# The first mixer of a two-block transformer: low parts on VectorE alone, paired attention scores, a gate with its features in partitions, and a new order

### What is the reference?

```python
proj = rms_norm(h, norm_mix_pre) @ w_in      # 1024 x 2832
dq, dk, dv, dz, db, da, aq, ak, av = split(proj)   # 4 x 512, 8, 8, 512, 128, 128
# gated DeltaNet, 4 heads of 128, forwards and backwards, in chunks of 64
q, k, v = split(silu(depthwise_conv5(concat(dq, dk, dv))))
q, k = l2_norm(q) * 128 ** -0.5, l2_norm(k)
beta, g = sigmoid(db), -exp(a_log) * softplus(da + dt_bias)
o = scan(forwards) + scan(backwards)  # per chunk: a triangular inverse, then a state S
o_dn = rms_norm(o, dn_out_norm) * silu(dz)
# grouped attention, 8 query and 2 key heads of 64, no mask
aq, ak = axial_rope(rms_norm(aq)) * 64 ** -0.5, axial_rope(rms_norm(ak))
o_at = softmax(aq @ ak.T) @ av
h = h + rms_norm(concat(o_dn, o_at) @ w_out)
```

### What was edited?

- **Low parts.** `shares` gives GpSimd no half of the first mixer: VectorE makes all low parts. The decay masks (`gates`), the squares and the scaling of k and of the attention's rows leave GpSimd too; it keeps powers, `MT0` and some of `meta` and `scan`.
- **Squares on ScalarE.** `ktok` makes k's sums of squares by 12 activations with a summed read-out (four heads for each of three token tiles); `kv`, `q` and `qp` square there too. The writes of k and of the attention's rows get a second activation from the same bank.
- **Rotation of both axes at once.** `rotate` does the two axes and all heads of a token tile in one instruction each, the two tiles in turn: 12 instructions for q, 12 for k. q's reciprocal norm is no longer multiplied into q: `gqa` takes it as the scale of the exponential.
- **Gate with features in partitions.** `z` uses `up`: four halves `z.0` to `z.3`, one for each head, with silu straight into `ZT`; the norm's weight is now a column (`ONW`). `z.2` and `z.3` move into `STAGE_2`, behind the scan. The product with the gate is made after the output has been turned (`on`, i >= 5).
- **Unscaled probabilities, scores in pairs.** A score step makes two heads of one token tile, whose operands lie in partitions 0 to 63 and 64 to 127, one maximum over both, and two exponentials. Probabilities are turned unscaled; the value product takes them as weights, and all eight heads of a token tile share bank 7; one reciprocal and one product (`("o", c)`) scale them all. `gt` (`gqa_turn`) then turns the result.
- **Taps of two blocks in turn.** VectorE takes the taps of `conv.i-1` and `conv.i` alternately, both behind `conv.i`.
- **Order.** `conv.4` and `conv.5` stand before `inv.2` and `inv.3`; `vtok.0` stands right behind `conv.7` and `silu.1`; the load of the post-norm's row (`load_row`) waits for `mx_lo[1, 3]`.

The diff, cut to its core (after the lists, `gqa` of TensorE, `ktok` of ScalarE, `conv` of VectorE, `rows` of GpSimd):

```diff
 STAGE_1 = steps_of(
     "ba gates.0 conv.0 conv.1 gates.1 conv.2 gates.2 conv.3 gates.3 silu.0 kv.0 kv.1 ktok.0 ktok.1 kv.2 kv.3 start.0 start.1 "
-    "meta.0 q.0 q.1 inv.0 meta.1 q.2 inv.1 q.3 q.4 rows.0 z.0 solve z.1 z.2 z.3 z.4 inv.2 inv.3 meta.2 conv.4 inv.4 conv.5 "
-    "inv.5 meta.3 conv.6 inv.6 rows.1 conv.7 silu.1 inv.7 meta.4 conv.8 inv.8 vtok.0 conv.9 inv.9 vtok.1 vtok.2 rows.2 "
-    "meta.5 conv.10 inv.10 meta.6 rows.3 conv.11 silu.2 inv.11 in.0 in.1 inv.12 gqa.0 qp.0 inv.13 gqa.1 qp.1 inv.14 gqa.2 "
-    "qp.2 gqa.3")
+    "meta.0 q.0 q.1 inv.0 meta.1 inv.1 q.2 q.3 q.4 rows.0 z.0 solve z.1 conv.4 inv.2 conv.5 inv.3 meta.2 inv.4 conv.6 inv.5 "
+    "meta.3 conv.7 inv.6 silu.1 vtok.0 rows.1 inv.7 meta.4 conv.8 inv.8 rows.2 conv.9 inv.9 vtok.1 vtok.2 inv.10 conv.10 "
+    "meta.5 inv.11 conv.11 inv.12 meta.6 silu.2 in.0 inv.13 in.1 gqa.0 inv.14 qp.0 gqa.1 qp.1 gqa.2 qp.2 gqa.3")
 STAGE_2 = steps_of(
-    " ".join(f"scan.0.{i} gqa.{2 * i + 4} scan.1.{i} gqa.{2 * i + 5}" for i in range(8)) +
-    " on.0 og.4 on.1 og.5 on.2 og.6 on.3 og.7 on.4 on.5 on.6")
+    " ".join(f"scan.0.{i} gqa.{2 * i + 4} scan.1.{i} gqa.{2 * i + 5}" for i in range(8)).replace("gqa.19", "gt") +
+    " on.0 z.2 on.1 z.3 on.2 og.4 on.3 og.5 on.4 og.6 on.5 og.7 on.6")
...
-        shares = [(half_of(("up", 2, 0, 0)) + AHEAD, 2), (half_of(("aqkv", 0)) + AHEAD, 0),
+        shares = [(half_of(("up", 2, 0, 0)) + AHEAD, 0), (half_of(("aqkv", 0)) + AHEAD, 0),
...
                 if r == 1:
-                    sp.wait_ge(*on_o["z", 1])
+                    sp.wait_ge(*mx_lo[1, 3])
...
             def gqa(i):
+                if i < 16 and i % 2 == 0:
...
+                    for s in range(2):
+                        hp = slice(64 * s, 64 * s + 64)
+                        ins = e.matmul(PS[:, 4 + s, 0:272], QTG[hp, h // 2, 128 * c:128 * c + 128], KTG[hp, h // 4, :], start=True, stop=True)
...
+                if 2 <= i < 18:
+                    j = i - 2
...
+                    pe.wait_ge(*gq_a["e", j])
+                    pe.wait_ge(*emptied[6])
                     for kt in range(2):
+                        e.transpose(PS[:, 6, 128 * kt:128 * kt + 128], p[:, 128 * kt:128 * kt + 128], idn)
...
+                    emptied[6] = gq_a["m", j]
+                if i >= 3:
...
+                    pe.wait_ge(*gq_a["m", j])
+                    pe.wait_ge(*emptied[7])
+                    e.matmul(w, PT[j % 2][:, 0, :], KVS[:, 0, v], start=True, stop=False)
...
             def ktok(i):
...
+                    for h in range(4):
...
+                        act(junk[:, h, :], x[:, h, :], ACT.Square, acc=SSK[0:tn, c, h:h + 1]).then_inc(*kt_a.step(("s", c, h)))
+                    act(KTOK[:, c, :, :] if c < 2 else KMT[0:16], x, ACT.Copy).then_inc(*kt_a.step(c))
...
             def conv(i):
                 ahead(HALF_CONV[i])
+                if i % 2 == 0:
+                    return
                 for n, j in enumerate(TAPS):
+                    for k in (i - 1, i):
...
+                        dv.wait_ge(*(cv_v[k, TAPS[n - 1]] if n else cv_2[k]))
...
             def rows(i):
                 if i == 0:
+                    po.wait_ge(*gr_v["k0"])
+                    power(RKA, RKA, nh_of(RKA), gr_o.step("rk"))
                     power(RQ, RQ, nh_of(RQ), gr_o.step("rq"))
```

More of the change, by code:

```diff
@@ L1056, in on, with gqa_turn @@
+            def gqa_turn():
+                for j in range(4):
+                    pe.wait_ge(*emptied[4 + j])
+                    for c in range(2):
+                        pe.wait_ge(*gq_v["o", c])
+                        ins = e.transpose(PS[:, 4 + j, 128 * c:128 * c + 128], GO[:, c, 128 * j:128 * j + 128], idn)
+                    emptied[4 + j] = mg_lo[4 + j]
+                ins.then_inc(*gq_p.step("g"))
             def on(i):
@@ L1071, in _ @@
                                solve=solve, qp=qp, **{"in": gqa_in}))
-            in_order(STAGE_2, dict(scan=scan, gqa=gqa, on=on, og=og))
+            in_order(STAGE_2, dict(scan=scan, gqa=gqa, gt=gqa_turn, z=z, on=on, og=og))
             for k in range(2):
@@ L1470, in on, with qp @@
             def on(i):
+                if i == 1:
+                    ac.wait_ge(*sc_v[0]["o", 1])
+                    for h in range(4):
+                        act(ON[1][:, h, :], O[1][:, h, :], ACT.Square, acc=SO[:, 1, h:h + 1]).then_inc(*on_a.step(h))
                 if i >= 5:
                     for h in (2 * i - 10, 2 * i - 9):
-                        ac.wait_ge(*on_p[h])
-                        act(MH[:, h, :], PS[:, h, 0:256], ACT.Copy).then_inc(*mx_hi.step((1, h)))
-            in_order(STAGE_1, dict(gqa=gqa, ba=ba, gates=gates, conv=conv, silu=silu, kv=kv, q=q, z=z, ktok=ktok, start=start, inv=inv, meta=meta,
+                        ac.wait_ge(*on_v["y", h])
+                        ac.wait_ge(*prep["cols"])
+                        act(MH[:, h, :], ZT[:, h, :], ACT.Copy, scale=ONW).then_inc(*mx_hi.step((1, h)))
+            def qp(i):
+                if i == 0:
+                    ac.wait_ge(*cv_s[3])
+                    ac.wait_ge(*gr_v["k", 1, "s2"])
+                    act(QSQ, CV[:, 0:4, 16:272], ACT.Square).then_inc(qp_a, 1)
+            in_order(STAGE_1, dict(gqa=gqa, qp=qp, ba=ba, gates=gates, conv=conv, silu=silu, kv=kv, q=q, z=z, ktok=ktok, start=start, inv=inv, meta=meta,
                                **{"in": gqa_in}))
-            in_order(STAGE_2, dict(scan=scan, gqa=gqa, on=on, og=og))
+            in_order(STAGE_2, dict(scan=scan, gqa=gqa, gt=gqa_turn, z=z, on=on, og=og))
             for k in range(3):
@@ L1594, in _ @@
             between(6)
-        def rope_parts(x, c, nh):
-            parts = []
-            for ax in range(2):
-                xa = x.rearrange("p h (a s f) -> p h a s f", a=2, s=2)[:, :, ax, :, :]
-                f = slice(32 * c + 16 * ax, 32 * c + 16 * ax + 16)
-                parts.append((xa[:, :, 0, :], xa[:, :, 1, :], bc(C["cos"][:, f], nh, 1), bc(C["sin"][:, f], nh, 1)))
-            return parts
-        hf = lambda x, nh: x[:, 0:16 * nh].rearrange("p (h f) -> p h f", h=nh)
         @block.vector
@@ L1719, in gates @@
                     dv.wait_ge(s_cst, 16)
-                    for j in (1, 3):
+                    for j in range(4):
                         d, c = DECAYS[j]
```

500 lines of the change are left out of this document (221 added, 279 removed).

### What does the profiler show before the change?

How to read it: one execution, slowest core, us unless ns; L and a number is a source line. 1 busy time by engine, 2 the same in 40 slices (tenths; PEclk the granted TensorE clock), 3 DMA queues, 4 the chain that set the end, 5 groups by cost and what they waited for, 6 DMA issues and landing times.

```text
span 1155.4 us, 17635 instructions
## 1 busy us (share of the span) xinstructions
PE 1085.7 (94%) x7367; PEld 971.7 (84%) x7367; DVE 649.2 (56%) x923; ACT 555.2 (48%) x907; POOL 244.6 (21%) x200
## 2 busy tenths in 40 slices
PE   6988998997999999999879999999999999999998
PEld 4877985666999998888757999999899868999997
DVE  4677863464655555446786555555634436555554
ACT  5543332224544445655435444444676656444443
POOL 2454431043000000586542000000332220000000
PEclk8988995898999999999889999999999999999999
DMA  7323210014565565443233655555444324665551
GB/s 253 111 73 110 74 37 1 1 39 144 160 205 185 180 204 176 149 149 110 107 107 105 192 196 175 193 183 187 141 130 144 109 75 133 193 204 183 184 181 73
DMA packets 113951, 160.47 MB, mean 139 GB/s; under 512 B 3776, under 2 KB 97088, under 8 KB 113872
## 3 DMA queue, kind: packets, MB, share of 16 engines
q1 hardware_dynamic: 113872, 159.35, 42.6%
HBM read 158.29 MB, written 1.05 MB: 138 GB/s over the span
## 4 chain that ended last, share of the span: by engine, by line
PE 79%; DVE 10%; ACT 4%; issue 3%; POOL 3%; DMA 0%; SPq 0%; DVEq 0%; POOLq 0%; ACTq 0%
PE PS L584 22%; PE PS L586 21%; PE PS L585 21%; ACT SCR L1226 3%; POOL SM L2133 1%; PE PS L611 1%; DVE SCR L2058 1%; PE PS L826 1%; PE PS L1187 1%; PE PS L1028 1%; POOL WL L2129 1%; DVE H L1665 1%; DVE SCR L1739 1%; PE PS L1210 1%; PE PS L978 1%
## 5 line engine op out<-in xcount | busy, mean ns | idle before, releaser
L1226 ACT ACTIVATE WH<-RAW 128x1024 fp32r<-128x1024 f32 (+1 forms) x291 | 304.0, 1054 | 240.0 <-PE PS L586 239.7
L1618 DVE TENSOR_TENSOR WL<-RAW,WH 128x1024 fp32r<-128x1024 f32 x226 | 283.1, 1260 | 220.0 <-ACT WH L1226 220.0
L584 PE MATMUL PS<-UH,WH 128*128 128x256 f32 (+2 forms) x1128 | 320.3, 284 | 3.5 <-POOL WL L2129 3.4
L586 PE MATMUL PS<-UH,WL 128*128 128x256 f32 (+2 forms) x1128 | 319.8, 284 | 0.0
L585 PE MATMUL PS<-UL,WH 128*128 128x256 f32 (+2 forms) x1128 | 319.7, 283 | 0.0
L584 PEld LDWEIGHTS PS<-UH,WH 128*128 128x128 f32 (+1 forms) x1128 | 213.6, 189 | 6.3 <-POOL WL L2129 3.5
L585 PEld LDWEIGHTS PS<-UL,WH 128*128 128x128 f32 (+1 forms) x1128 | 213.0, 189 | 1.8
L586 PEld LDWEIGHTS PS<-UH,WL 128*128 128x128 f32 (+1 forms) x1128 | 213.8, 190 | 0.6
L2129 POOL TENSOR_TENSOR WL<-RAW,WH 128x1024 fp32r<-128x1024 f32 (+1 forms) x65 | 155.1, 2397 | 194.1 <-ACT WH L1226 194.1
L584 PE MATMUL PS<-WH,MH 128*128 128x512 f32 (+1 forms) x464 | 178.7, 385 | 5.3 <-DVE ML L2064 3.0
L585 PE MATMUL PS<-WL,MH 128*128 128x512 f32 (+1 forms) x464 | 175.9, 379 | 0.0
(11 more groups left out here) (286 smaller groups left out, 1283.8 us busy)
## 6 DMA issues: line engine op xcount, KB each, us to landing
RAW<-in_gu SPq DMA_DIRECT2D x44, 1024.0 KB, 5.1
RAW<-in_dn SPq DMA_DIRECT2D x22, 1024.0 KB, 4.8
RAW<-in_w_up SPq DMA_DIRECT2D x16, 1024.0 KB, 5.8
RAW<-in_w_down SPq DMA_DIRECT2D x16, 1024.0 KB, 4.9
RAW<-in_a_qkv SPq DMA_DIRECT2D x12, 1024.0 KB, 5.1
RAW<-in_w_in SPq DMA_DIRECT2D x11, 1024.0 KB, 5.2
RAW<-in_kv_w SPq DMA_DIRECT2D x8, 1024.0 KB, 5.3
RAW<-in_w_out SPq DMA_DIRECT2D x4, 1024.0 KB, 4.9
```

What stands on the lines that cost most here:

```text
L584: e.matmul(o, lh, rh, start=start, stop=False)
L586: return e.matmul(o, ll, rh, start=False, stop=stop)
L1226: return e.activation(o, i, func, bias=bias, scale=scale, accum_out=acc)
L1618: e.tensor_tensor(half_view(WL, n_), half_src(n_), half_view(WH, n_).bitcast(F32), SUB).then_inc(s_lo_dve, 1)
```

### How fast was the old version?

| | |
|---|---|
| three runs | 1154.0, 1157.95, 1157.96 us |
| median | 1157.95 us |
| the profiled execution: own time, span | 1157.22 us, 1155.4 us |
| TensorE busy | 1085.7 us (94% of the span) |
| VectorE, ScalarE, GpSimd busy | 649.2, 555.2, 244.6 us |
| mean granted TensorE clock | 0.964 of full |
| the first mixer, from `ba`'s matmul to the end of the output projection | 19.85 to 278.96 us |

### Faster or slower?

The edit saved 2.3% of the run time.

The changed kernel takes 1129.37 us (median of four runs, 1128.02 to 1132.7), the kernel before 1156.76 beside it; the ratio is 0.9771, between 0.9742 and 0.9800. That is 27 us, where the forecast was 18. The profiled execution took 1129.53 us, its span 1127.7.

A forecast was written before the change was run, and what follows sets the result against it. The prediction took TensorE as the bound, 79% of the chain that ended last. Its four pieces summed -10.6 + 1.9 - 6.0 - 3.1 = -17.8 to 1139.4 us profiled, 1140 for the median, range 1126 to 1156.

The forecast's parts named there:

- Piece 1: Up to the start of `inv.4`: 105.2 to 94.6 us, by an earlier start and a shorter VectorE chain.
- lock rule: Shared VectorE-GpSimd port, loser waits: would hold VectorE some 3 us beside q's norm power, giving 1143; left out.
- Piece 2: From `inv.4` to the first scan: 78.6 to 80.5 us, 1.9 worse, with new waits at `vtok.0` and `qp.2`.
- elsewhere: Between `inv.4` and the first scan: 1.0 us added for places not named.
- Piece 3: The scan: 62 to 56 us, made of 47 at full clock and 9 for half clock.
- A: The forecast itself: 1140 us, own range 1133 to 1149, scan clock 0.85 or less; chance 0.45.
- B: Rival: TensorE's clock is full in the scan, as the earlier 5.6 us pause goes; 1130 us, chance 0.20.
- D: Rival: clock lost before the scan doesn't return in the whole of it; 1166 us, chance 0.08.
- Piece 4: The output: 33.3 to 30.2 us, with `z.2` and `z.3` covering two waits for GpSimd's gate product, 5.5 in all.
- the 0.6 us of cover: In the output: VectorE's norm product must be done about 14.4 us in, TensorE comes at 15.0.
- C: Rival: VectorE bounds stage 1, each pair of conv blocks makes a wait, 11 us lost; 1151 us, chance 0.17.
- E: Rival: score pairs in two halves of the rows don't overlap, banks hold values back; +4.8, 1145 us, chance 0.10.

The follow-up runs named there:

- low_back: Changed kernel with GpSimd making every second low part of the first mixer again; 1144.77 us.
- warm_pause: Changed kernel with ten 128x128 identity products, results unused, laid into TensorE's pause before `qp.2`; 1122.71 us.
- copies_first: Changed kernel with ScalarE's two copies of turned probabilities ahead of the next exponentials, so `qp.2`'s bank is free sooner; 1127.86 us.
- gate_early: Changed kernel with `z.2` and `z.3` behind `z.1`, ahead of the inverses, instead of behind the scan; 1126.06 us.
- no_pauses_busy_10: Changed kernel with `z.2`, `z.3` early, taps of `conv.4`, `conv.5` behind `meta.2`, `inv.7` before `vtok.0`, rotation behind `conv.8`, ten identity products before `qp.2`; 1118.11 us.

### Why was the prediction right, and where it was short?

The direction and the places were right: the time came from the four pieces of the first mixer, TensorE's waits went and came where they were said to, and the rest of the kernel stayed (877.04 against 876.44). The size was 10 us short, spread over all pieces, and inside the pieces some errors cancel, which is luck.

**Piece 1** was 3 us short. The step that was mis-sized is the way to VectorE's start: the early start of TensorE and the squares of `ktok`. TensorE's transposes of k, in the kernel before and in the changed kernel, and the squares in the changed kernel, on ScalarE:

```profile
51.18 1.03 PE L778 MATMUL PS<-CST,SCR 128*128 128x128 f32 x8
```
```profile
47.02 1.04 PE L781 MATMUL PS<-CST,SCR 128*128 128x128 f32 x8
47.66 0.28 ACT L1236 ACTIVATE SCR<-PS 128x128 f32<-128x128 f32 x1 [1.87 <-PE PS L781]
47.83 0.19 ACT L1236 ACTIVATION_READ_ACCUMULATOR SCR<-PS 128x1 f32 x1
47.93 0.27 ACT L1236 ACTIVATE SCR<-PS 128x128 f32<-128x128 f32 x1
```

The four squares of a token tile follow each other in 0.25 on average, not 0.50: the read-out overlaps the next activation's start. My lower bound, 0.42, had added the two durations of the earlier trace rows, whose rows themselves overlap (172.70 + 0.49 is later than 173.09). Twelve cost 3, not 6, and they stand where GpSimd's and VectorE's own squares stood, which the forecast didn't take off: from the transposes to VectorE's first product it is 8.31 us, where it was 8.10. The transposes themselves begin 4.2 sooner, not 1.9. So the whole early start reaches VectorE, whose chain begins at 55.33; the forecast had set the early start against the squares and kept 59.3 without a sum:

```profile
55.33 0.69 DVE L1799 TENSOR_TENSOR SCR<-SCR 128x512 f32<-128x512 f32 x1 [2.87 <-ACT SCR L1236]
...
87.57 3.33 DVE L1762 SCALAR_TENSOR_TENSOR SCR<-PS,COLS,SCR 128x270 f32<-128x270 f32 x8
90.82 0.34 DVE L1875 TENSOR_TENSOR SCR<-SCR,CST 16x64 f32<-16x64 f32 x2
91.22 0.38 PE L895 MATMUL PS<-CST,SCR 16*16 16x16 f32 x8 [4.00 <-DVE SCR L1875]
```

The first three lines are VectorE's, the last is TensorE's. The chain itself, 55.33 to 91.16, is 35.8 long; the forecast was 34.9. The products that GpSimd's low parts held up are gone (`low_back` brings them back). The taps ahead of `meta.2` cost 3.3 of the 4.2 given to them, which hides that one held-up place is left. VectorE and GpSimd in the changed kernel, in order of time:

```profile
74.82 5.09 POOL L2182 TENSOR_TENSOR SM<-SM 128x6 f32<-128x6 f32 x2 [12.21 <-DVE SM L1937]
...
79.56 0.23 DVE L1850 TENSOR_TENSOR SCR<-SCR 128x48 f32<-128x48 f32 x1
79.88 3.14 POOL L2259 TENSOR_TENSOR SCR<-SCR,SM 16x512 f32<-16x512 f32 x2
80.06 0.92 DVE L1850 TENSOR_TENSOR SCR<-SCR 128x24 f32<-128x24 f32 x1
80.90 3.20 DVE L1638 TENSOR_TENSOR WL<-RAW,WH 128x1024 fp32r<-128x1024 f32 x2
```

Beside the two products of `meta` that GpSimd kept (L2259) the smallest mask takes 0.92, where a larger one took 0.23, and two low parts take 3.20 instead of 2.35: 1.5 us of the chain that the forecast had not put in.

**The shared port.** The forecast took the trace's side against the Trainium skill's lock rule ("SBUF — State Buffer", the part on the port that VectorE and GpSimd share) for powers. The rows above agree with it: beside GpSimd's two powers (L2182, 74.82 to 79.91) VectorE's products from and to SBUF took their usual time, 0.23 for the one at 79.56, and the 3 us that the rule would add aren't there. For low parts and for L2259 rule and runs agree (2.32 and 2.50 in `low_back`, 0.92 here).

**Piece 2** was 3.2 us short. The waits at `vtok.0` and `qp.2`, 2.27 and 3.13, are the 2.8 and 3.1 forecast. The half clock behind `meta.2` costs 2.7 (7.00 at 0.61) where 3.4 was put, of the 1.0 "elsewhere" about half came (TensorE's idle time beside the two waits is 0.85, where 0.3 stood beside the 5.6 and the 1.3 before), and the pause of 1.3 at L913 in the kernel before, which I had left in, is gone.

**Piece 3** was 3.3 us short, in two terms, and a third takes some of it back. The eight waits of a pair, put at 2 more in sum, are hardly there: the scan has 2.26 us without work, where it had 2.82 before, and 1.8 of both are the same two waits (L1011). That is 2.6 short. And half clock lasts 13.11 us of the scan instead of 18, at a cost of 6.6 instead of 9. Values were put too low. One step of the scan in the changed kernel:

```profile
187.39 0.73 PE L1032 MATMUL PS<-SCR 64*128 64x272 f32 x4
...
188.44 0.33 PE L1051 MATMUL PS<-SCR 128*128 128x64 f32 x2
188.61 0.39 PE L1052 MATMUL PS<-SCR 128*128 128x64 f32 x2
188.93 0.43 PE L1053 MATMUL PS<-SCR 16*128 16x64 f32 x2
```

From 188.44 to the next product at 189.28 three value products take 0.84, not 0.73: 1.6 for the fifteen sets. At full clock the window would be 52.73 less 6.6, 46.2, where the forecast said 47.

**The clock.** A and B were both partly right: the clock did fall at `qp.2`, as A has it, and came back at 181.9, after 13 us of the scan instead of the 25 of the earlier trace rows. The scan's 0.88 lies between A's sign, 0.85 or less, and B's, 1.00. B's time, 1130, was reached by other terms, so that is no mark for B. D is excluded by the rows at 1.00 from 181.90 on. The sentence of the Trainium skill ("TensorE: Matmul & The Clock Gate", Part 1), "activity releases the throttle", agrees with `warm_pause`, where the products in the pause leave the clock at 1.00. It disagrees with `copies_first`, where TensorE was busy 7.47 of 8.00 us and the clock stood at 0.50. What decides between the two isn't shown by these runs and stays open, above all as the same products in the same order ran at either level.

**Piece 4** came out at 29.14 for 30.2, TensorE busy all of it, but partly for the wrong reason: without `z` TensorE waits 1.03 there, for VectorE, and not 5.5 for GpSimd, as `gate_early` shows. Nothing came to depend on the 0.6 us of cover that the forecast counted.

**Rivals C and E.** VectorE is busy 48.71 of 77.27 us in piece 2, less than the 56.63 of the earlier trace rows, so C's bound didn't come. Some of this work only moved ahead of `inv.4`, but over both pieces, from 17 us to the first scan, it fell too, from 117.37 to 107.58, though VectorE makes all low parts. So what it takes over weighs less than what it is rid of and what its own products no longer lose beside GpSimd (busy 75.61 us there before, 17.43 after); the runs don't split these two. E is excluded by the pair's 0.73.

### What carries over to other kernels?

Moving the low parts off GpSimd paid twice here: VectorE makes one in 1.22 us instead of 2.4, and its own products from and to SBUF, which took 2.1 to 2.7 beside GpSimd's low parts, take 0.2 to 0.7. But most of it came only once GpSimd's other work was gone as well: 5 us alone, 10 to 15 in the changed kernel. When prices are read from a trace, take the pitch at which instructions follow each other and not the sum of their durations: that halves a term here. And moving one step past a wait moves everything behind it on each engine's queue: of the trials that reorder steps, the one that left the rotation where it was gave its gain back, and the one that moved it kept it.

### What did the runs show of the hardware?

TensorE's clock was at 1.2 GHz for 25.12 us of uninterrupted work in the kernel before, and fell in one execution (`copies_first`) at products of 64 rows with no pause in the 38 us before, in products that ran at 2.4 GHz in the changed kernel and in `warm_pause`. With ten products of 128x128 in a pause of 3 us it stood at 2.4 GHz through the scan in the profiled run of `warm_pause`, with the same mean clock, 0.986, in all four; in that of `no_pauses_busy_10`, with the same ten products, it fell at the scan's start. A sum's read-out on ScalarE cost nothing beyond the activation's pitch: 0.25 us for 128x128 with it, and 0.27 for eight scaled activations of that size without it (54.17 to 56.3 in the changed kernel). A VectorE tap of 128x270 that depends on the one just before it took 0.52 us, and 0.42 when an independent one stood between. VectorE's products from and to SBUF were held up beside GpSimd's products of 128x1024 (2.50 instead of 0.28 us) and of 16x512 (0.92 instead of 0.2); beside its powers of 128x16 and 128x6 they weren't (0.23).
